# Inputs split as they land, four query units ahead of the key units, and the value product in three matmuls a chunk from common buffers

## The edit

The tokens are no longer normalised ahead of their split. ScalarE writes the high part of token x gain chunk by chunk as the input lands, VectorE the low part, and GpSimd no longer scales or splits them. The rate 1/rms, which is now made for all 280 columns at once just ahead of the fourth query unit, is multiplied into the finished queries, keys and values on the way out of PSUM. Four query units run before the first key unit, and the other twelve stand between the eight early key units, in place of eight ahead of them. In the value product the own tokens and the mixed tokens of a head are put side by side in a common buffer (`stage`), and a chunk takes three matmuls (both high parts x high weights, x low weights, both low parts x high weights) in place of four; two half-size folds in place of four follow for each head. Two slots of the weight ring come free at other points. Cut to its core:

```diff
@@ -78,11 +78,11 @@
-KEYS_BEHIND = {U_Q + j: i for i, j in enumerate(range(QU // 2, QU))}
-EARLY = len(KEYS_BEHIND)
+KEYS_AHEAD = {4 + 3 * i // 2: i for i in range(QU // 2)}
+EARLY = len(KEYS_AHEAD)
 KEY_PAGES = [0] * EARLY + [2] * (NPAGE + EARLY - DC) + [1] * (2 * (DC - EARLY) - NPAGE)
 TAIL_KEY = 10
-MIXING = ((0, 1), (2,), (3, 4), (5,))
+MIXING = ((0, 1), (2,), (3, 4), (), (5,))
 MIXING_PAGES = sum(len(pages) for pages in MIXING)
 assert sum(KEY_PAGES) == NPAGE
@@ -151,24 +151,25 @@
 def walk_queries():
-    yield "ahead", 0
-    yield "ahead", 0
-    key = None
     for what, n in walk("q"):
+        j = n[2] - U_Q if what == "unit" else None
+        if j in KEYS_AHEAD:
+            for k in range(2):
+                yield "half", (KEYS_AHEAD[j], k)
+                yield "ahead", 0
+        if j == 3:
+            yield "x_rates", 0
         yield what, n
         if what == "unit":
             for k in range(2):
                 yield "ahead", 0
-            key = KEYS_BEHIND.get(n[2])
-
-        if key is not None and not (what == "unit" and n[2] == BLOCKS[n[0]][-1][0]):
-            for k in range(2):
-                yield "half", (key, k)
-                yield "ahead", 0
-            yield "kv_out", key
-            if key == 0:
-                yield "rate", 0
-            key = None
+        if j in KEYS_AHEAD:
+            yield "kv_out", KEYS_AHEAD[j]
+        if j == 1:
+            yield "x_sum", 0
+        elif j == 3:
+            yield "rate", 0
+            yield "lam", 0
     yield "strips", 0
...
                 yield "ahead", 0
-        yield "x_half", (n // 2, n % 2)
-        yield "ahead", 0
+        if n < KG:
+            yield "x_half", (n // 2, n % 2)
+            yield "ahead", 0
+        if n == KG - 1:
+            yield "stage", 0
+            yield "stage", 1
     past = [(NPAGE - MIXING_PAGES + i // 2, i % 2) for i in range(4)]
     for v in range(DC):
         page = MIXING_PAGES + v
@@ -236,6 +241,8 @@
             yield "past_out", past.index((v, 0))
         if v == DC - 3:
             yield "head_sum", 0
+        if 0 < v < DC - 1:
+            yield "stage", v + 1
         yield "v_half", (v, 1)
         if v % 2:
             yield "v_out", v // 2
...
 HALF_AT = {half: n for n, half in enumerate(HALVES)}
-AHEAD = itertools.count(2)
+AHEAD = itertools.count(SPLIT)
 ATTENTION = [("split", HALVES[next(AHEAD)]) if what == "ahead" else (what, n) for what, n in ATTENTION]
...
     early_end = place["probs_turn", 0]
-    homes = {PROB_SLOT: place["past_out", 3], TURN_SLOT: place["x_half", (1, 1)], OWN_SLOT: last, VALUE_SLOT: last + 6}
+    homes = {PROB_SLOT: place["past_out", 3], TURN_SLOT: last, OWN_SLOT: place["stage", 1], VALUE_SLOT: last + 6}
     homes |= {at: last for at in MIXED_SLOTS}
...
@@ -779,16 +803,6 @@
             pool.dma_start(ids[:, :], table.to_broadcast([P, NPAGE])).then_inc(ids_full, 16)
-            wait_free(pool, ("mean", "kv"))
-            for g in range(4):
-                others = x[:, KG * g:KG * g + KG, R0:KEYS]
-                pool.tensor_tensor(others, others, rate_q[:, R0:KEYS].unsqueeze(1).broadcast_to([P, KG, KEYS - R0]),
-                                   ALU.mult).then_inc(kv_xn, 1)
-            for g in range(4):
-                at = slice(KG * g, KG * g + KG)
-                pool.wait_ge(kv_hi, g + 1)
-                pool.tensor_tensor(xlo[:, at, :], x[:, at, :], xhi[:, at, :].bitcast(F32), ALU.subtract)\
-                    .then_inc(kv_ready, 1)
             pool.wait_ge(ids_set, 1)
             for g in (n for kind, n in STREAM if kind == "p"):
                 if g == NPAGE + 4:
@@ -807,6 +821,9 @@
             wait_free(pool, ("v_fold", H - 2))
             wait_free(pool, ("v_fold", H - 1))
+            pool.tensor_tensor(v_own[:, :, :], v_own[:, :, :],
+                               rate_x[:, 0:R0].unsqueeze(1).broadcast_to([P, DC, R0]), ALU.mult).then_inc(v_scaled, 1)
+            pool.wait_ge(v_scaled, 1)
             pool.dma_start(v_out_d, v_own[:, :, :]).then_inc(v_stored, 16)
...
@@ -909,42 +926,29 @@
                         attention(what, n)
+            act.wait_ge(gains_full, 16)
             for g in range(4):
                 act.wait_ge(x_full[g], 16)
-                at = slice(KG * g, KG * g + KG)
-                act.activation(xsq[:, at, :], x[:, at, :], ACT.Square).then_inc(squared, 1)
-            root("q", R0, rate_q, ms_q)
+                for c in range(KG * g, KG * g + KG):
+                    inst = act.activation(xhi[:, c, :], x[:, c, :], ACT.Copy, scale=gains[:, c:c + 1])
+                inst.then_inc(kv_hi, 1)
+            split_hi(("w", U_Q))
+            act.wait_ge(kv_hi, 4)
+            act.activation(xq[:, :, 0:R0], xhi[:, :, 0:R0], ACT.Copy).then_inc(xq_hi, 1)
+            split_hi(("w", U_Q + 1))
             for g in range(4):
-                if g < 2:
-                    split_hi(("w", 0), (g,))
-                at = slice(KG * g, KG * g + KG)
-                act.wait_ge(xn_set, g + 1)
-
+                act.activation(xsq[g][:, :, :], x[:, KG * g:KG * g + KG, :], ACT.Square).then_inc(x_squared, 1)
             def attention(what, n):
-                if what == "unit":
-
-                    g = n[2] - U_Q - KV_HI_FROM
-                    if n[2] == U_Q:
-                        root("kv", KEYS - R0, rate_q[:, R0:KEYS], ms_q[:, R0:KEYS])
-                        wait_full(act, ("lam", 0))
-                        act.activation(lam_exp_of, ps[7][:, 0:2], ACT.Exp).then_inc(free[7], 1)
-                    elif 0 <= g < 4:
-
-                        at = slice(KG * g, KG * g + KG)
-                        act.wait_ge(kv_xn, g + 1)
-                        act.activation(xhi[:, at, :], x[:, at, :], ACT.Copy).then_inc(kv_hi, 1)
+                if what == "x_rates":
+                    root("x", KEYS, rate_x, ms_x)
+                elif what == "lam":
+                    wait_full(act, (what, n))
+                    act.activation(lam_exp_of, ps[7][:, 0:2], ACT.Exp).then_inc(free[7], 1)
                 elif what == "out":
                     act.wait_ge(half_used, halves_n(("w", BLOCKS[n][-1][0]), 1))
                     act.activation(rows[n % 4][0:2 * R0, :], ps[block_bank(n)[0]][0:2 * R0, :], ACT.Copy)\
                         .then_inc(y_out, 1)
-                elif what == "folded":
-
-                    act.wait_ge(cleared, 1)
-                    src, done = wait_full(act, ("fold", "q", n))
-                    act.activation(qT[:, KG * n:KG * n + KG, 0:R0], fold_view(TURN["fold", "q", n][0], R0, 0, KG),
-                                   ACT.Copy, scale=float(DH) ** -0.5).then_inc(done, 1)
                 elif what == "split":
                     split_hi(n[0], n[1:])
                 elif what == "tail":
...
                     if n >= 4:
                         wait_full(act, ("v_fold", n - 4))
-                    bank, _ = TURN["own", n]
+                    bank, _ = TURN["both", n]
                     act.activation(rows[n % 4][0:2 * R0, 0:VD], ps[bank][0:2 * R0, 0:VD], ACT.Copy)\
                         .then_inc(free[bank], 1)
                 elif what == "v_folded":
                     src, done = wait_full(act, ("v_fold", n))
                     if n == 0:
                         act.wait_ge(k_stored, 16)
-                    for to, at in ((v_own, 0), (oT, 2 * R0)):
-                        inst = act.activation(to[:, 2 * n:2 * n + 2, :], src[:, at:at + 2 * R0]
-                                              .rearrange("p (e t) -> p e t", e=2), ACT.Copy)
+                    by_chunk = src[:, 0:4 * R0].rearrange("p (e x) -> p e x", e=2)
+                    for to, k in ((oT, 0), (v_own, R0)):
+                        inst = act.activation(to[:, 2 * n:2 * n + 2, :], by_chunk[:, :, k:k + R0], ACT.Copy)
                     inst.then_inc(done, 1)
+                elif what == "stage" and n % 2 == 0:
+                    wait_stage(act, n)
+                    if n == 0:
+                        act.activation(pair[0][:, :, 1::2, :], by_part(xq[:, 0:DC // 2, :]), ACT.Copy)
+                    act.activation(pair[0][:, :, 0::2, :], by_part(mixed[:, 0:DC // 2, n // 2, :]), ACT.Copy)\
+                        .then_inc(staged_act, 1)
                 elif what == "past_rows":
                     act.wait_ge(half_used, halves_n(("p", 2 * NPAGE - 1), 0))
...
             for g in range(4):
-                at = slice(KG * g, KG * g + KG)
-                dve.wait_ge(x_full[g], 16)
-                steps.did(dve.tensor_scalar(hT[0][:, at, :], x[:, at, 0:R0], 1.0, None, ALU.mult))
-                dve.wait_ge(squared, g + 1)
-                steps.settle()
+                dve.wait_ge(kv_hi, g + 1)
                 for c in range(KG * g, KG * g + KG):
-                    inst = dve.tensor_scalar(x[:, c, :], x[:, c, :], gains[:, c:c + 1], None, ALU.mult)
-                steps.did(inst)
-
-
-            def x_lo(g):
-                at = slice(KG * g, KG * g + KG)
```

(177 more changed lines are left out.)

51 lines of the change are left out of this document (22 added, 29 removed).

## What the kernel has to compute

```python
# layer 0
q, k, v = diff_qkv(rmsnorm(h, mix_norm[0]), w_qkv)             # 2048 x 6144
a = softmax(q1 k1^T + alibi) - lam * softmax(q2 k2^T + alibi)  # 8 heads, past pages + new
h += (rmsnorm(a v, subln_gain) * (1 - lam_init)) @ w_o
h += swiglu(rmsnorm(h, ffn_norm[0]))                           # w_gate_up, w_down
# layer 1
h += pool_mix(rmsnorm(h, mix_norm[1]), state)                  # trailing means, w_pool
h += swiglu(rmsnorm(h, ffn_norm[1]))
y = rmsnorm(h, final_norm)
```

## Baseline

| | |
|---|---|
| time, median of 3 | 1286.2 us |
| profiled execution | 1289.39 us, span 1287.8 us on core 1 |
| TensorE busy | 1059.6 us (82%) |
| VectorE busy | 966.0 us (75%) |
| ScalarE busy | 823.9 us (64%) |
| GpSimd busy | 122.9 us (10%) |
| HBM read | 387.47 MB, 302 GB/s over the span |
| low part of one half, VectorE, L1063 | 1250 ns x700 |
| high part of one half, ScalarE, L869 | 1051 ns x700 |

### One profiled run, no edit

One profiled execution on the slowest core, in us unless ns is written; L12 is line 12 of the kernel. 1 busy time (PEld: TensorE's weight loads), 2 busy tenths in 40 slices (PEclk: granted clock), 3 DMA queues, 4 the chain that ended last, 5 costly groups with the idle time before them and its releaser, 6 DMA issues.

```text
span 1287.8 us, 18481 instructions; the slowest of 8 cores (1270.8 to 1287.8 us)
## 1 busy us (share of the span) xinstructions
PE 1059.6 (82%) x5686; PEld 731.3 (57%) x5686; DVE 966.0 (75%) x1048; ACT 823.9 (64%) x992; POOL 122.9 (10%) x108
## 2 busy tenths in 40 slices
PE   6699999799987899877777777757998777777776
PEld 5499989789985656445444544435544444343333
DVE  6965566388748899777777778777998777777776
ACT  5555444376746688767766766646887666776664
POOL 0601111112100200000100000012000000000000
PEclk9699999899989999999999899978999999999998
DMA  9867687459978999999999999999999999999992
GB/s 284 292 227 237 220 273 245 150 200 309 340 244 272 338 342 336 336 339 340 336 337 338 339 336 340 335 338 311 336 339 335 337 334 337 336 335 337 336 334 90
DMA packets 54253, 390.16 MB, mean 303 GB/s; under 512 B 6208, under 2 KB 6224, under 8 KB 7216
## 3 DMA queue, kind: packets, MB, share of 16 engines
q1 hardware_dynamic: 49072, 354.09, 81.8%
q0 software_dynamic: 4944, 34.85, 8.2%
q10 hardware_dynamic: 144, 0.05, 0.0%
HBM read 387.47 MB, written 1.49 MB: 302 GB/s over the span
## 4 chain that ended last, share of the span: by engine, by line
PE 38%; DMA 34%; DVE 9%; SPq 7%; ACT 6%; issue 5%; POOL 0%; ACTq 0%; DVEq 0%; POOLq 0%
DMA raw<-wgu 18%; PE ps L1454 14%; DMA raw<-wdn 13%; PE ps L1516 8%; SPq L767 7%; DVE low L1063 6%; ACT highs L869 5%; PE ps L1689 4%; DMA raw<-wpool 3%; PE ps L1551 2%; PE ps L1593 2%; PE ps L1664 1%; PE ps L1465 1%; PE ps L1531 1%; PE ps L1431 1%
## 5 line engine op out<-in xcount | busy, mean ns | idle before, releaser
L1063 DVE TENSOR_TENSOR low<-raw,highs 128x1024 fp32r<-128x1024 f32 x700 | 843.7, 1250 | 241.9 <-ACT highs L869 239.2
L869 ACT ACTIVATE highs<-raw 128x1024 fp32r<-128x1024 f32 x700 | 704.6, 1051 | 291.3 <-DMA raw<-wgu 87.9
L1454 PE MATMUL ps<-highs,xs 128*112 128x512 f32 (+1 forms) x784 | 331.0, 422 | 116.0 <-DVE low L1063 93.4
L1454 PE MATMUL ps<-low,xs 128*112 128x512 f32 (+1 forms) x784 | 313.0, 399 | 0.0
L1454 PEld LDWEIGHTS ps<-highs,xs 128*112 128x112 f32 (+1 forms) x784 | 128.7, 164 | 281.3 <-issue 251.4
L1454 PE MATMUL ps<-highs,hid 128*112 128x512 f32 (+1 forms) x352 | 149.1, 424 | 64.0 <-DVE low L1063 63.6
L1454 PEld LDWEIGHTS ps<-low,xs 128*112 128x112 f32 (+1 forms) x784 | 129.9, 166 | 31.6 <-issue 2.1
L1454 PE MATMUL ps<-low,hid 128*112 128x512 f32 (+1 forms) x352 | 141.2, 401 | 0.0
L1454 PEld LDWEIGHTS ps<-highs,hid 128*112 128x112 f32 (+1 forms) x352 | 57.8, 164 | 142.6 <-issue 128.8
L1516 PE MATMUL ps<-xhi,highs 128*128 128x280 f32 x256 | 77.6, 303 | 0.0
L834 POOL TENSOR_TENSOR hid<-hid,hid 128x224 fp32r<-128x224 f32 (+1 forms) x22 | 29.0, 1320 | 504.3 <-ACT hid L1035 504.3
(11 more groups left out here) (175 smaller groups left out, 976.9 us busy)
## 6 DMA issues: line engine op xcount, KB each, us to landing
raw<-wgu SPq DMA_DIRECT2D x176, 1024.0 KB, 33.1
raw<-wdn SPq DMA_DIRECT2D x88, 1024.0 KB, 34.1
raw<-wkv SPq DMA_DIRECT2D x32, 1024.0 KB, 7.5
raw<-wq SPq DMA_DIRECT2D x16, 1024.0 KB, 14.1
raw<-wo SPq DMA_DIRECT2D x16, 1024.0 KB, 10.4
raw<-wpool SPq DMA_DIRECT2D x4, 1024.0 KB, 33.1
x_rows<-x SPq DMA_DIRECT2D x4, 560.0 KB, 7.9
raw<-x_units SPq DMA_DIRECT2D x2, 1024.0 KB, 6.2
```

The source lines that it names most:

```text
L869: act.activation(highs[(n - 1) % SPLIT][:, :], raw[slot][:, HALF * k:HALF * k + HALF], ACT.Copy)\
L1063: dve.tensor_tensor(lo, raw[slot][:, HALF * k:HALF * k + HALF], hi.bitcast(F32), ALU.subtract)\
L1454: mm = pe.matmul(ps[bank][0:2 * r, :], stationary[:, c0 + c, :], w, start=(k == 0 and c == 0 and part == 0), stop=(k == last and c == KG - ...
```

## Forecast, written ahead of the run

The prediction took TensorE to set the pace up to about 400 us and DMA after that; 22 us from the start and 8 from the value product made 30 us off, 1256 us, range 1242 to 1272.

## Timing with the edit

Run time stayed within half a per cent, up by 0.3%.

The change takes 1288.0 us (median of 15 runs, 1285.5 to 1315.6) against 1284.8 us for the kernel before in the same measurement (15 runs). The ratio is 1.003, with a 95% interval of 1.0016 to 1.0043: no gain of 2% or 30 us, but a loss of 0.3% that the measurement tells from zero. The profiled execution has a span of 1286.4 us on core 5.

The account below looks back on a forecast made before the run.

Parts of the forecast that it names:

- The start: Up to the first key product: without the wait for the rates, the point at 68 us comes at about 46.
- What sets the pace: Past about 400 us DMA sets the speed, before that TensorE; an early lead should all reach the end.
- the term of 22 us: Start of the kernel: the point that was at 68 us comes at about 46, 22 us less.
- The value product: Value product: a pair takes 2.35 us on TensorE instead of 2.82, VectorE needs 2.5; 8 of 14 us kept.
- The slack: At 380 to 400 us DMA is only 0.59 busy, room for the value product's 8 us.
- The way to the other side: Start gains only some 10 us, VectorE holding back splits; value product empties the ring: 1274 us, within 2% (chance 0.31).

Follow-up runs that it names:

- the buffers filled once: The changed kernel with the common buffers filled for head 0 only, the 14 later staging copies left out: 1283.0 us, ratio 1.0039 to the kernel before.
- The second run of the change: The unaltered change measured again on another chip, against the kernel before: 1281.8 us, ratio 1.004.

## Afterwards

### Why the prediction was wrong

I predicted 1256 us, 30 us less, in two terms: 22 us from a start without the wait for the rates (the factors 1/rms of the tokens), and 8 us from a value product with three matmuls a chunk in place of four. Measured were 3 us more.

**The main cause.** The start was worth 9 us at the ninth key unit, not 22, and the value product took 4 to 7 us back instead of giving 8. The copies into the common buffers stand in the queues of ScalarE and VectorE behind weight splits, and the last one behind the reciprocal of the head rates, and TensorE waits for them: from the start of the eleventh of the 16 value units to the start of the sixteenth the change took 39.2 us, against 31.9 before. With the same copies queued ahead of the splits, and the head rates behind the last copy, the same stretch took 30.5 us. That kernel took 1269.6 us in the median against 1281.8 for the change and 1274.2 for the kernel before on the same chip; compared only over executions in which no core had a mean clock under 0.94, it was 6.8 us faster than the change.

**What sets the pace.** That the part behind 400 us runs at the speed of DMA held: DMA is 1.00 busy at 500 to 700 us before and after. That a lead gained ahead of it reaches the end is borne out, but thinly. With the old value product kept and only the start changed, a lead of 7 us at 410 us came out as 7 to 10 us at the end (1266.4 and 1268.8 us against 1276.0) in the two of ten executions in which no pair of cores ran at a lower clock. Over all ten the median was 1281.8 us, 0.2% above the kernel before, with an interval on both sides of zero.

**The start, step that failed: the term of 22 us was mis-sized.** That the slow low splits come from GpSimd's work beside them fits: about 3 us each before (6.16 us for two), 1.19 with GpSimd idle. The first key unit came 24.3 us earlier, at 43.7 us, where I had expected 35: TensorE started at 20.8 us and not at 17, and after its four query units stood 5.8 us for the rates, whose transposes are queued ahead of the first key unit, and 1.5 us more behind them. From there the 24.3 us went like this: 9.25 for the query units that are now done later, which are five of 1.85 us and not the four that I counted, as the kernel before did nine ahead of its first key unit; 2.4 as the first key unit ran partly at half clock (8.97 against 6.59 us); 2.0 as TensorE waited until 123.4 us for the rows of the last query unit, which no key unit follows any more; and about 1.8 behind that at half clock. That leaves 8.8 by this sum, and 9.0 in the trace at the ninth key unit. The prediction took the new sum of squares off the lead at this place too, but it ran between the second and the third query unit, ahead of the first key unit. It had neither the queue position of the rates, nor the half clock, nor the wait at the end of the queries.

**The value product, step that failed.** I counted 2.35 us for a value half with its page half on TensorE (measured: 1.42 + 0.93), allowed VectorE's 2.5, and took the DMA share of 0.59 at 380 to 400 us for slack that the faster product could use. (32 halves at 0.47 us less are 15 us, too, and not the 14 from which I kept 8.) The twenty pairs of halves took 59.8 us, as before (59.9). TensorE was not alone in setting that time even before: there it was busy for all 60 us from 293 us on, and DMA for 0.99 of them. With only two matmuls a chunk the pairs still took 57.8 us, and without the later copies 57.0, with DMA at 0.97 to 0.99. So TensorE's waits for copies in that part, 11.1 us in the change's trace, were mostly time that it would have spent waiting for weights. The slack was real, but it lies at the chain of the head rates, not where TensorE got faster. And I took the copies for engine time only; they are waits in the order of two queues. ScalarE and VectorE work through theirs strictly in order, says the Trainium skill ("TensorE: Matmul & The Clock Gate", section "Architectural detail: the array is 16× 32×32, not 1× 128×128"); the trace agrees, with a copy of 0.63 us that starts at 389.14, behind the 2.26 us reciprocal and the operations on the rates that follow it, while TensorE waited 4.4 us.

**The way to the other side.** As the strongest way to miss I had named a start of 10 us and a value product that empties the ring, 1274 us. The first half came true in size (9 us), but for other reasons: I had VectorE holding back the splits, and it was the rates, the fifth query unit, the wait at the end of the queries and the half clock. The second was too mild, as I let a faster value product be worth nothing and not less.

**What stays open.** In the output projection, at 416 us, the change is 1.5 us ahead of the kernel before in the two profiles (mean of the cores), and at the end it is 1.3 us behind. DMA is idle for 5.0 us at 800 to 900 us against 3.7, and moves some 0.2 MB less at 500 to 800 us. One profile each can't say whether that is the change's doing. Nor do these two profiles hold the 3.3 us of the medians: the profiled execution of the kernel before was 4.6 us above its median, and its slowest core ends 1.4 us behind that of the change (1287.8 and 1286.4 us). A pair of cores at a lower clock is no explanation: in twelve of the change's fifteen runs of that measurement, and they carry the ratio, no core has a mean clock under 0.94. And the kernel before with nothing but the new value product was 3.8 us late in the output projection, but 6.9 us in the median time on its own chip; the 3 us between the two were not followed either.

### What to carry to other kernels

When a faster product needs an operand copied into place, price the copy by its position in the queue of the engine that makes it: put it as early as its buffer is free, and ahead of splits that wait for the product itself. When key units and query units are interleaved so that one engine's copy-out hides under the next unit, the last unit of the row needs such a cover too. Where DMA is already nearly full in the stage that is made faster, as it was here at 0.99 before the change, look for the gain in the stage where DMA idles, which here was the chain of the head rates. And count what stands ahead of a point by its matmuls in the trace: one query unit miscounted was 1.85 us of the lead.

### What the runs showed of the hardware

I had not expected a third level of the clock. With the start alone changed, cores 6 and 7 of the profiled execution are granted 0.81 from about 50 us, some 7 us into the key units, until 213 us, with a step to 0.5 of 3 us between; the two end their keys 16 us after the others. With the buffers filled once four cores had it in the same stretch. With two products a chunk cores 4 and 5 had it from 453 to 615 us, where DMA sets the pace, and at the end of the run they are no later than the others. The second run of the change has it behind 877 us on cores 6 and 7. In one stretch there, core 6 and then core 1, at nearly the full clock:

```profile
880.00:1260.00 380.00, 329.09 (x1263) 186.32 (x1261) 307.84 (x272) 278.46 (x308) 20.05 (x17) 0.81 0.97 330
```

```profile
880.00:1260.00 380.00, 312.17 (x1264) 164.36 (x1264) 311.45 (x279) 281.90 (x313) 17.20 (x17) 0.99 0.97 330
```

TensorE is busier at the lower clock (329 for 312 us) and does the same number of matmuls, with DMA at 0.97 on both. In the kernel before, pairs of cores with a mean clock of 0.93 to 0.94 are frequent on the chip on which the start alone was run, and cost nothing (1273.7 us with cores 2 and 3 at 0.932 and 0.940). So the same lower clock is free in one stretch and cost a pair of cores 16 us in another. With the new start a pair at a lower clock ended late in eight of ten executions, with the kernel before on the same chip in three of 25. That the earlier load on TensorE brings this about was not tried.

The Trainium skill describes a peak-current limit that holds a whole die at 13/16 of the clock ("TensorE: Matmul & The Clock Gate", section "Seeing it yourself"). The level agrees, 0.81 in these traces; that it takes a whole die doesn't, as cores 4 and 5, on the die of cores 6 and 7, had 0.98 at 50 to 135 us and 1.00 at 135 to 213 us in the profile of the start alone.
